# Small vectors loaded as rows, x on two issuing queues, x turned by threes

### What does this kernel compute?

```python
def rmsnorm(x, g):
    r = lax.rsqrt(jnp.mean(xf * xf, axis=-1, keepdims=True) + EPS)
    return (xf * r).astype(x.dtype) * g

for i in range(DEPTH):          # DEPTH = 2
    z = rmsnorm(x, g_norm[i]) @ w_in[i]      # 1024 -> 3328
    q, k, v, ga, bg, cg, hc, gc = split(z)
    oa = attention(rope(q), rope(k), v, sinks[i])      # window 128
    yc = causal_conv(cg * hc, conv_w[i])               # width 3
    mix = concat([oa * silu(ga), bg * yc * silu(gc)])
    x = x + mix @ w_out[i]
    x = x + sigmoid(x @ w_pg[i]) * (p[i] @ w_pp[i])
y = rmsnorm(x, g_final)
```

### What was edited?

The norm weights, the final norm weights and the convolution taps, until now loaded with one value to a partition, are loaded as rows of 128 values and turned by TensorE; VectorE and ScalarE copy them out. x comes on both issuing queues, even blocks on ScalarE's, odd ones on SyncE's. Three blocks of x are turned ahead of each of the first three groups (before: six, three and none). VectorE squares blocks 1, 3, 5 and 7 between its remainders, and ScalarE squares the other five after the last conversion of x.

```diff
@@ SyncE
-                        for b in range(0, NB, 2):
+                        for b in range(1, NB, 2):
                             sp.dma_start(xnat[:, b, :], x_prompt[0, b * P:(b + 1) * P, :]).then_inc(x_in[b], 16)
-                        sp.dma_start(xnat[P - NS:P, NB, :], x_sample.rearrange("b s d -> (b s) d")).then_inc(x_in[NB], 16)
...
-                                    sp.dma_start(cwT[:, i, r, :], conv_w[i, r].rearrange("(k p) -> p k", p=P))\
-                                      .then_inc(consts_in, 16)
...
-                            sp.dma_start(gT[:, DEPTH, :], g_final.rearrange("(k p) -> p k", p=P)).then_inc(S["gf_in"], 16)
+                        sp.dma_start(rows_v[0:KT, :], g_final.rearrange("(k p) -> k p", p=P)).then_inc(S["vec_in"], 16)
+                        sp.dma_start(rows_v[KT:KT + DEPTH * 12, :], conv_w.rearrange("l r (k p) -> (l r k) p", p=P))\
+                          .then_inc(S["vec_in"], 16)
@@ GpSimd
-            pool.wait_ge(S["g_in"], 16)
+            pool.wait_ge(S["g_taken"], 1)
@@ TensorE
             pe.wait_ge(const_made, 6)
+            pe.wait_ge(S["g_in"], 16)
+            nc.tensor.transpose(g_turn, rows_g[:], ident[0:DEPTH * KT, 0:DEPTH * KT]).then_inc(S["g_turned"], 1)
...
-                            for b in range(3 * c + 3 if c else 0, min(3 * c + 6, NB + 1)):
+                            for b in range(3 * c, 3 * c + 3):
                                 turn_x(b)
                             pe.wait_ge(S["x_lo"], 3 * c + 3)
+                            pe.wait_ge(S["g_taken"], 1)
...
+                            if l == 0:
+                                pe.wait_ge(S["vec_in"], 32)
+                                nc.tensor.transpose(pO[:, 8 * DB:8 * DB + KT + DEPTH * 12], rows_v[:],
+                                                    ident[0:KT + DEPTH * 12, 0:KT + DEPTH * 12])
@@ ScalarE
-                sc.dma_start(gT[:, 0:DEPTH, :], g_norm.rearrange("l (k p) -> p l k", p=P)).then_inc(S["g_in"], 16)
-                for b in range(1, NB, 2):
-                    sc.dma_start(xnat[:, b, :], x_prompt[0, b * P:(b + 1) * P, :]).then_inc(x_in[b], 16)
+            sc.dma_start(rows_g[:], g_norm.rearrange("l (k p) -> (l k) p", p=P)).then_inc(S["g_in"], 16)
+            for b in range(0, NB, 2):
+                sc.dma_start(xnat[:, b, :], x_prompt[0, b * P:(b + 1) * P, :]).then_inc(x_in[b], 16)
+            sc.dma_start(xnat[P - NS:P, NB, :], x_sample.rearrange("b s d -> (b s) d")).then_inc(x_in[NB], 16)
...
                 if b == 0:
                     split_weights(0)
 
-                for i in {3: (0,), 4: (1, 2), 5: (3,), 6: (4,), 7: (5,), NB: range(6, NB + 1)}.get(b, ()):
-                    square_x(i)
-                if b == 6:
+                if b == 5:
                     split_weights(1)
+            for b in range(0, NB + 1, 2):
+                square_x(b)
@@ VectorE
             ve.wait_ge(const_made, 6)
+            ve.wait_ge(S["g_turned"], 1)
+            V.tensor_copy(gT[:].rearrange("p l k -> p (l k)"), g_turn).then_inc(S["g_taken"], 1)
             for b in range(NB + 1):
...
                                 ALU.subtract).then_inc(S["x_lo"], 1)
+                if b in DVE_SQUARES:
+                    if b > 1:
+                        ve.wait_ge(S["x_sq_dve"], b // 2)
+                    V.scalar_tensor_tensor(kT[:, 0:D], xnat[:, b, :], 1.0, xnat[:, b, :], ALU.mult, ALU.mult,
+                                           accum_out=nr[:, 6, b:b + 1]).then_inc(S["x_sq_dve"], 1)
```

More of the change, by code:

```diff
@@ L131, in hybrid_trunk @@
     NTAIL = 5 + 2 * DS
-    CONSTS = 16 * (1 + DEPTH * 4)
+    CONSTS = 16 * (1 + DEPTH)
     with ExitStack() as ctx:
@@ L182, in hybrid_trunk @@
         diag, _ = place("diag", [P, NB + 1, P], F32, off)
-        tmp, _ = place("tmp", [P, 2, CH], F32)
+        tmp, vec_at = place("tmp", [P, 2, CH], F32)
         gate, _ = place("gate", [P, 2, CH], F32)
@@ L193, in hybrid_trunk @@
         utail, _ = place("utail", [P, 4, 2 + NS], F32)
-        gT, _ = place("gT", [P, DEPTH + 1, KT], F32)
-        cwT, _ = place("cwT", [P, DEPTH, 3, 4], F32)
+        gT, _ = place("gT", [P, DEPTH, KT], F32)
+        vecT, _ = place("vecT", [P, KT + DEPTH * 12], F32)
+        rows_g, _ = place("rows_g", [DEPTH * KT, P], F32, vec_at)
+        rows_v, _ = place("rows_v", [KT + DEPTH * 12, P], F32, vec_at + P * 4)
         sink, _ = place("sink", [P, DEPTH, H], F32)
@@ L210, in hybrid_trunk @@
         aux = psum("aux", [P, 4, 512])
+        gfT = vecT[:, 0:KT]
+        cwT = vecT[:, KT:].rearrange("p (l r k) -> p l r k", l=DEPTH, r=3)
         pS = aux[:, 0:2, :].rearrange("p a n -> p (a n)")
@@ L215, in hybrid_trunk @@
         x_turns = [aux[:, 0:2, :], aux[:, 2:4, :], ring[:, 2:4, :]]
+        g_turn = ring[:, 1, 0:DEPTH * KT]
+        DVE_SQUARES = (1, 3, 5, 7)
         y_turns = [pS] + [ring[:, i:i + 2, :].rearrange("p a n -> p (a n)") for i in (0, 2)]
@@ L228, in hybrid_trunk @@
             tail_ready tail_turned tail_taken tail_out p_in p_turned2 p_hi p_lo pad_ready
-            gf_in y_scaled y_turned y_ready0 y_ready1 y_out cache_out dve_step pool_step""".split()
+            vec_in vec_taken g_turned g_taken x_sq_dve y_scaled y_turned y_ready0 y_ready1 y_out cache_out dve_step pool_step""".split()
         S = {n: ctx.enter_context(nc.semaphore(n)) for n in names}
@@ L288, in _ @@
                     if w == 2:
-                        with nc.allow_non_contiguous_dma("a few small vectors, one value to a partition"):
-                            for i in range(DEPTH):
-                                for r in range(3):
-                                    sp.dma_start(cwT[:, i, r, :], conv_w[i, r].rearrange("(k p) -> p k", p=P))\
-                                      .then_inc(consts_in, 16)
-                                sp.dma_start(sink[:, i, :], sinks[i:i + 1, :].to_broadcast([P, H])).then_inc(consts_in, 16)
-                            sp.dma_start(dmask[:], decode_mask).then_inc(consts_in, 16)
-                            sp.dma_start(gT[:, DEPTH, :], g_final.rearrange("(k p) -> p k", p=P)).then_inc(S["gf_in"], 16)
+                        sp.dma_start(rows_v[0:KT, :], g_final.rearrange("(k p) -> k p", p=P)).then_inc(S["vec_in"], 16)
+                        sp.dma_start(rows_v[KT:KT + DEPTH * 12, :], conv_w.rearrange("l r (k p) -> (l r k) p", p=P))\
+                          .then_inc(S["vec_in"], 16)
+                        for i in range(DEPTH):
+                            sp.dma_start(sink[:, i, :], sinks[i:i + 1, :].to_broadcast([P, H])).then_inc(consts_in, 16)
+                        sp.dma_start(dmask[:], decode_mask).then_inc(consts_in, 16)
                     if f == (1 if l else 2):
@@ L649, in square_x @@
                 if b:
-                    sc.wait_ge(S["x_sq"], b)
+                    sc.wait_ge(S["x_sq"], b // 2)
                 nc.scalar.activation(diag[r0:P, 0:KT, :].rearrange("p a n -> p (a n)"), xnat[r0:P, b, :], ACT.Square,
@@ L705, in _ @@
                           .then_inc(S["sc_taken"], 1)
+                        if l == 0:
+                            nc.scalar.activation(vecT[:], pO[:, 8 * DB:8 * DB + KT + DEPTH * 12], ACT.Copy)\
+                              .then_inc(S["vec_taken"], 1)
                     if 1 <= f < 6 and c == NCH - 1:
@@ L828, in _ @@
                     if l == DEPTH - 1:
-                        if s == 0:
-                            sc.wait_ge(S["gf_in"], 16)
-                        nc.scalar.activation(last, last, ACT.Copy, scale=gT[:, DEPTH, f:f + 1]).then_inc(S["y_scaled"], 1)
+                        nc.scalar.activation(last, last, ACT.Copy, scale=gfT[:, f:f + 1]).then_inc(S["y_scaled"], 1)
             for part in range(2):
@@ L911, in _ @@
                 else:
-                    ve.wait_ge(S["x_sq"], NB + 1)
+                    ve.wait_ge(S["x_sq"], NB // 2 + 1)
+                    ve.wait_ge(S["x_sq_dve"], NB // 2)
                     mean(l, nr[:, 6, :])
@@ L1054, in _ @@
                     if kind == "hc":
+                        if l == 0 and j == 0 and c == 0:
+                            ve.wait_ge(S["vec_taken"], 1)
                         ve.wait_ge(fr, uses(g % 4, g + 1))
```

### Where does the old version spend its time?

One profiled execution on the slowest core, in us unless ns is written; L12 is line 12 of the kernel. 1 busy time (PEld: TensorE's weight loads), 2 busy tenths in 40 slices (PEclk: granted clock), 3 DMA queues, 4 the chain that ended last, 5 costly groups with the idle time before them and its releaser, 6 DMA issues.

```text
span 1226.8 us, 18225 instructions
## 1 busy us (share of the span) xinstructions
PE 1187.1 (97%) x7302; PEld 1129.9 (92%) x7302; DVE 739.2 (60%) x1286; ACT 424.5 (35%) x919; POOL 319.0 (26%) x149
## 2 busy tenths in 40 slices
PE   5999899999999999999999989999999999999997
PEld 5999888888899999999999988887889999999997
DVE  2356879798535444466623587988945454444554
ACT  5311545445233222333321044454522332223333
POOL 2324321222222221221322432222122312221110
PEclk9999899999999999999999999999999999999998
DMA  7533101110121122111053311110111122121103
GB/s 210 147 84 87 34 21 32 35 35 20 41 44 58 52 53 61 43 44 53 26 155 88 87 36 35 35 31 28 30 35 35 42 69 69 41 65 44 44 1 142
DMA packets 127946, 70.40 MB, mean 57 GB/s; under 512 B 43156, under 2 KB 123860, under 8 KB 127832
## 3 DMA queue, kind: packets, MB, share of 16 engines
q1 hardware_dynamic: 122400, 61.33, 17.6%
q10 hardware_dynamic: 5464, 7.92, 2.6%
HBM read 59.10 MB, written 6.76 MB: 54 GB/s over the span
## 4 chain that ended last, share of the span: by engine, by line
PE 83%; DVE 12%; ACT 2%; DMA 1%; issue 1%; ACTq 0%; DVEq 0%
PE ring L399 73%; PE aux L422 2%; DVE yc L1063 2%; PE aux L455 2%; DVE up L1059 2%; PE aux L444 1%; PE aux L457 1%; DVE yc L1061 1%; DMA xnat<-in_x_prompt_dram 1%; DVE st L953 1%; PE aux L430 1%; DVE comb L1032 1%; DVE st L1034 1%; DVE tmp L983 0%; ACT comb L757 0%
## 5 line engine op out<-in xcount | busy, mean ns | idle before, releaser
L399 PE MATMUL ring<-act,ws 128*128 128x352 f32 x6048 | 995.6, 324 | 0.5 <-DVE rot L978 0.3
L399 PEld LDWEIGHTS ring<-act,ws 128*128 128x128 f32 x6048 | 974.1, 189 | 1.6 <-DVE act L891 0.5
L375 POOL TENSOR_TENSOR ws<-stage,ws 128x1024 fp32r<-128x1024 f32 (+1 forms) x84 | 212.0, 2524 | 841.5 <-ACT ws L629 841.5
L638 ACT ACTIVATE act<-tmp 128x352 fp32r<-128x352 f32 x120 | 59.6, 497 | 278.2 <-DVE tmp L1097 143.6
L629 ACT ACTIVATE ws<-stage 128x1024 fp32r<-128x1024 f32 (+1 forms) x84 | 91.5, 1089 | 110.5 <-issue 61.3
L371 POOL TENSOR_TENSOR stage<-stage,gT 128x1024 f32<-128x1024 f32 x52 | 107.3, 2064 | 24.3 <-DMA stage<-in_w_in_dram 13.4
L884 DVE TENSOR_TENSOR act<-tmp,act 128x352 fp32r<-128x352 f32 x120 | 73.6, 614 | 60.3 <-ACT act L638 59.5
L1117 DVE TENSOR_TENSOR tmp<-ring,gate 128x352 f32<-128x352 f32 x48 | 25.2, 524 | 75.0 <-ACT gate L816 75.0
L1095 DVE TENSOR_TENSOR tmp<-ring,act 128x352 f32<-128x352 f32 x48 | 25.2, 524 | 63.4 <-PE ring L399 63.4
L757 ACT ACTIVATE comb<-comb,st 128x128 f32<-128x128 f32 x128 | 49.9, 391 | 32.0 <-DVE st L1040 31.9
L722 ACT ACTIVATE gate<-gate 128x352 f32<-128x352 f32 x48 | 23.8, 496 | 101.8 <-DVE gate L985 76.3
(11 more groups left out here) (167 smaller groups left out, 930.0 us busy)
## 6 DMA issues: line engine op xcount, KB each, us to landing
stage<-in_w_in_dram SPq DMA_DIRECT2D x36, 512.0 KB, 3.9
stage<-in_w_in_dram SPq DMA_DIRECT2D x32, 256.0 KB, 3.8
stage<-in_w_pg_dram SPq DMA_DIRECT2D x16, 512.0 KB, 3.8
rot<-raw ACTq DMA_DIRECT2D x32, 132.0 KB, 2.3
stage<-in_w_out_dram SPq DMA_DIRECT2D x32, 128.0 KB, 2.8
stage<-in_w_out_dram SPq DMA_DIRECT2D x16, 256.0 KB, 3.1
out_dram<-xnat SPq DMA_DIRECT2D x8, 512.0 KB, 2.9
xnat<-in_x_prompt_dram SPq DMA_DIRECT2D x4, 512.0 KB, 7.1
```

The lines of the kernel that those rows point to most:

```text
L375: nc.gpsimd.tensor_tensor(ws[:, s, 1, 0:n, :], stage[:, s, 0:n, :], ws[:, s, 0, 0:n, :].bitcast(F32), ALU.subtract).then_inc(w_lo, 1)
L399: mm = nc.tensor.matmul(out, ws[:, w % 2, wp, kw, :], x[:, xp, kx, cs], start=(i == 0 and wp == 0 and xp == 0), stop=(i == n - 1 and wp == 1))
L638: nc.scalar.activation(dst, tmp[:, s % 2, :], ACT.Copy).then_inc(S["hi_out"], 1)
```

### How fast was the old version?

| what | value |
|---|---|
| time, median of 3 runs | 1225.64 us (1225.3 to 1227.38) |
| span of the profiled execution | 1226.8 us |
| PE busy | 1187.1 us (97%) |
| DVE, ACT, POOL busy | 739.2, 424.5, 319.0 us |
| PE busy in 0 to 10 / 10 to 16 / 16 to 21.6 us | 1.94 / 1.21 / 5.03 us |
| PE busy in 21.6 to 28 / 28 to 32.4 / 32.4 to 40.4 us | 6.40 / 4.22 / 7.89 us |
| PE busy in 40.4 to 44.2 / 44.2 to 60 us | 2.27 / 15.79 us |
| PE busy in 60 to 1200 / 1200 to 1226.8 us | 1122.53 / 19.76 us |

### Did it help?

Change in run time: +0.79%.

The changed kernel takes 1236.33 us (1232.76 to 1238.39) beside 1225.47 us of the kernel before: ratio 1.0079, 95% interval 1.0058 to 1.0101. It is slower. Timed once more, it took 1235.8 us beside 1226.68 us: ratio 1.0075, 1.0059 to 1.0091.

A forecast was written before the change was run, and what follows sets the result against it. The first norm's broadcast, at 41.61 us before, was taken to move the end: 7.7 us gained at the start, lost again with 3.6 to 4 us more, gave 1229.8 us, 8 in 10 between 1226.8 and 1235.

The forecast's parts named there:

- each stage showing its own latency: TensorE turns three blocks, multiplies, turns three more; formerly six were turned ahead of the first group and conversions ran under it.
- The new loads gain, and the gain is lost behind them: Start of the kernel: first group 7.7 us earlier, that gain lost before the broadcast and 3.6 to 4 us more.
- The first group starts at T = 14 us: Load near 8 us, two turns of 1.06, conversion 1.02, VectorE's remainder 1.22, square and remainder; 21.68 us before.
- Each group takes 4.1 us: TensorE's groups: 4.1 us each, so the second group starts at T + 11.1 and ends at T + 15.2.
- can add a few: Left outside the sum: gaps in TensorE's work, and VectorE and GpSimd in each other's way, adding a few us.
- ScalarE's squares, ending T + 25 us, set the broadcast at T + 31.2: Last conversions end at T + 18.7, five squares of 1.25 follow to T + 25; 6.2 us more to the broadcast.
- the fourth group ends ahead of it near T + 29: TensorE's fourth group would end near T + 29, ahead of the broadcast of the first norm.
- the sum from T on: From first group's start: groups, turns, conversions, remainders and ScalarE's squares to T + 25, then 6.2 us to the broadcast.
- Splitting the squares: Four of nine squares of x moved to VectorE, the other five behind ScalarE's last conversion, 1.25 us each.

### Why was the prediction right in direction and wrong in size?

The prediction was 1229.8 us, 1226.8 to 1235, with 0.73 for slower; measured were 1236.33 and, again, 1235.8 us, above the range. Slower was right, and so was the mechanism in the main, each stage showing its own latency. The size was under half of what came: 4.2 us were forecast (1229.8 against 1225.64), 10.9 and 9.1 us measured. Two terms of the sum were too small, the start of the first group and the length of a group behind a wait.

The main cause of the loss is the order of the turns: three blocks of x turned ahead of each of the first three groups, in place of six, three and none. With that one line put back and all the rest of the change kept, the kernel took 1222.84 us, against 1236.33 us with it and 1226.83 us before (timed beside it). In the old order the conversions and remainders of later blocks run under the groups of earlier ones; by threes, TensorE stands still while ScalarE and VectorE prepare a stage, 11.0 us in three waits where the groups of the kernel before wait 0.2, and then they stand still while TensorE multiplies.

Point by point:

- **The new loads gain, and the gain is lost behind them.** Right. The forecast was a start 7.7 us earlier (14 us against 21.68), all lost and more. The start was 5.2 us earlier (16.48 us). With the loads alone, in the old order and with all squares on ScalarE, the first group started at 16.00 us and the kernel took 1221.52 us, ratio 0.996 (0.9946 to 0.9974). The norm weights as rows landed 3.0 us after their issue, where one value to a packet took 12.4. The Trainium skill (DMA: Bandwidth & Descriptors, "Why small descriptors are slow (HBM only)") says that each packet and each DMA operation carries a fixed overhead. The two durations, for the same 8 KB, go that way; how much of the difference is that overhead, no run here shows.
- **The first group starts at T = 14 us.** This term was too small by 2.5 us (16.48 us). Its own parts do not add up to it: 8 us for the load, two turns of 1.06, a conversion of 1.02 and three steps of some 1.22 on VectorE make 14.8. The other 1.7 us were left out, on ScalarE: the chain there goes through two conversions (1.02 and 0.92 us) and, between them, the high part of the first weight tile (0.95 us); the sum had one conversion. The turns came out right as a sum only, one of 1.98 us in the chain where two of 1.06 were counted. The load's 8 us came near too (7.7 us), with some luck: the forecast took the 14.7 us at the head of the old chain for the first load of x, and there it was the second block that landed then; the first was turned from 7.29 us on.
- **Each group takes 4.1 us.** This is the step that failed most (2.9 us at the broadcast; the start, above, 2.5). The 4.11 us came from a stretch in which TensorE had hardly stopped. In the changed kernel the same 24 matmuls took 5.47, then 5.68 us, and the next 48 took 9.43 us where twice 4.11 is 8.2, each time behind a wait of 3.5 to 4.0 us, with a granted clock of 0.72 and 0.70 in the first two stretches: partly at 1.2 GHz. With unused transposes in those waits, and nothing else changed, the granted clock of the first group's stretch was 1.00 and the groups took 4.13, 4.09 and 8.00 us. The Trainium skill (TensorE: Matmul & The Clock Gate, "What's actually happening") says that the lower clock is the default and that activity lifts it; the filled waits agree (first group 4.13 us with them, 5.47 without). The prediction named gaps in TensorE's work as something that "can add a few" microseconds and left them out of its sum. Waits of 2.4 to 2.9 us did no less: with VectorE's squares moved behind its last remainder, the groups behind such waits took 5.65, 5.66 and 9.51 us.
- **ScalarE's squares, ending T + 25 us, set the broadcast at T + 31.2, and the fourth group ends ahead of it near T + 29** (T is the start of the first group). This came out the other way round: the squares ended at T + 26.8 (43.23 us), but the fourth group, slowed by the clock, only at T + 33.1 (49.58 us), and the broadcast followed that. With the waits filled with unused transposes the forecast order held: the broadcast was released by the norm's diagonal, behind the squares, at T + 30.0. So the broadcast came 4.2 us later than forecast (49.42 against 45.2 us): 2.5 from the start, 2.9 from the clock, less 1.2 that the sum from T on had too much.
- **What the parts are worth**, by when TensorE's groups resume behind the broadcast of the norm's factor, in steps: before 44.21 us; the loads alone 38.48 (5.7 us won); with the squares split 39.91 (1.4 lost, of which some 0.7 is x landing later in that one trace); by threes, with VectorE's squares last and the waits filled, 46.97 (7.1 lost); with the squares back among the remainders 49.11 (2.1 lost); with the waits unfilled 51.91 (2.8 lost). The last two, taken in the other order, are 2.1 for the clock and 2.9 for the squares. The last three are one decision, the order of the turns with what it exposes, and make 12.0 us. Of the 7.1, up to 2.5 may belong to the place of the squares, behind the last conversion and the last remainder; squaring earlier in this order was not tested.
- **Splitting the squares.** The prediction did not see that it gives nothing: ScalarE's five, put behind its last conversion, end at 31.05 us, no earlier than its nine between the conversions, 29.67 us (both in the old order with the new loads; some 0.7 us of the difference is x landing later in the first). Behind the last conversion the five take 5.95 us in a row; of the nine, six stood ahead of it.
- **Left open.** Two traces of the changed kernel resume 7.7 and 8.5 us later than the kernel before, while the medians differ by 10.9 and 9.1 us. The forecast missed by 6.5 and 6.0 us, and 4.2 and 5.0 of that stand at the broadcast. The part of a median that is not in those traces was not located. From the resume on, two traces of the changed kernel differ by 4.3 us (1179.1 and 1183.4), most of it in step with the granted clock, which in the eleven stretches of 100 us from 100 to 1200 us falls short of 1.00 by 0.10 and 0.13 in all (some 3 us, an estimate from these figures). Why one execution has more such time than another stays open.

### What carries over to other kernels?

Where a producer chain of several engines feeds an in-order engine, count the latency of the chain at each place where that engine waits: work issued ahead of the wait (here the turns of three more blocks) is what hides it, and spreading that work evenly over the stages exposes the chain in every one. Price TensorE's work behind such a wait at the lower clock too, not only from rows of a busy stretch; filling the wait with unused transposes gave 2.8 us back, but putting the turns back ahead of the wait gave 12.0. A bundle of changes can hold a gain and a larger loss: here the loads alone were worth 5.3 us of the median (1221.52 against 1226.83).

### What was not expected of the hardware?

- The first turn of eight transposes takes about twice as long as later ones (1.98 us against 0.89 in the chain of the changed kernel), in a stretch whose granted clock the profile gives as 1.00 (0 to 16 us). So the granted clock alone did not show this slow start; the durations did.
- VectorE and GpSimd held each other up on some instructions. The same diagonal of 128x1152 took 1.36 us when GpSimd's instruction began after it, and 3.50 to 3.60 us when GpSimd's began just ahead. In the changed kernel the wait fell on the small instruction behind it instead, one of 16 columns that otherwise takes 0.16 us. The timeline of the changed kernel:

```profile
45.85 1.36 DVE L935 TENSOR_TENSOR diag<-ident,nr 128x1152 f32<-128x1152 f32 x1
46.96 2.51 POOL L378 TENSOR_TENSOR ws<-stage,ws 128x1024 fp32r<-128x1024 f32 x1 [15.04 <-ACT ws L639]
47.12 2.38 DVE L940 TENSOR_SCALAR nsink<-sink 128x16 f32<-128x16 f32 x1
```

and that of the changed kernel with unused transposes in TensorE's waits:

```profile
42.85 2.39 POOL L378 TENSOR_TENSOR ws<-stage,ws 128x1024 fp32r<-128x1024 f32 x1 [12.26 <-ACT ws L641]
42.93 3.53 DVE L937 TENSOR_TENSOR diag<-ident,nr 128x1152 f32<-128x1152 f32 x1
46.38 0.16 DVE L942 TENSOR_SCALAR nsink<-sink 128x16 f32<-128x16 f32 x1
```

In both, the end of VectorE's long instruction follows that of GpSimd's, at once (49.50 and 49.47 us) or some 1.2 us behind it (46.46 and 45.24 us), which is near the diagonal's own 1.36 us. Why the one holds up the other was not tested here.
